# Sample's GLA heads nine pairs apart, their outputs two pairs later, output projection over six pairs, entering states loaded behind the gate slab

## What was changed

The sample's four GLA heads start nine pairs apart instead of ten, and the outputs of the first three are put two pairs later. The output projection's eight pieces stand on six pairs, and the norm, the first query, its score and the selection of block 32 stand on pairs of their own from s + 51 to s + 61. The second query and the selection of block 33 move into the places that the rule of all other blocks gives. On the queue of the weight loads, each head's entering state is loaded after the gate slab instead of ahead of it.

```diff
--- before.py
+++ after.py
@@ -107,7 +107,7 @@
     plan.put("act", exps, "exps_of", g)
 
 
-def gla_head(plan, z, h, b):
+def gla_head(plan, z, h, b, late=0):
     plan.put("pe", b, "la", z, h)
     plan.put("act", b + 1, "la", z, h)
     plan.put("pe", b, "qk", z, h, 0)
@@ -127,6 +127,7 @@
     plan.put("pe", b + 7, "update", z, h)
     plan.put("dve", b + 9, "att", z, h)
     plan.put("dve", b + 10, "states", z, h)
+    b += late
     plan.put("pe", b + 9, "out", z, h)
     plan.put("act", b + 10, "out", z, h)
     plan.put("dve", b + 12, "out", z, h)
@@ -185,7 +186,7 @@
     p.put("pe", s + 120, "tokens", 0, 1)
     p.put("act", s + 120, "tokens", 0, 1)
     for g in range(3, BLOCKS):
-        if g not in (4 * PH, 4 * PH + 1):
+        if g != 4 * PH:
             select(p, g, 8 * g - 10, 8 * g - 8, 8 * g - 6, 8 * g - 5)
     s = 2 * W
     p.put("act", s, "drain", 1, 0)
@@ -201,23 +202,22 @@
     p.put("pe", s + 5, "z", 1)
     p.put("dve", s + 7, "z", 1)
     for h in range(HEADS):
-        gla_head(p, 1, h, s + 6 + 10 * h)
+        gla_head(p, 1, h, s + 6 + 9 * h, 2 if h < HEADS - 1 else 0)
     for n in range(C):
-        p.put("pe", s + 48 + n, "gla_out", 1, n)
+        p.put("pe", s + 45 + 3 * n // 4, "gla_out", 1, n)
     for j in range(4):
-        p.put("dve", s + 48 + 2 * j + 1 + 3, "gla_out", 1, j)
+        p.put("dve", s + 45 + 3 * (2 * j + 1) // 4 + 2, "gla_out", 1, j)
     for t in (1, 2):
-        norm(p, t, 3, s + 57, s + 57, s + 58, s + 60, s + 59)
-    queries(p, 1, 1, 0, s + 61, s + 61, s + 61, 0)
-    p.put("pe", s + 61, "tokens", 1, 1)
-    p.put("act", s + 61, "tokens", 1, 1)
-    select(p, 4 * PH, s + 63, s + 63, s + 63, s + 63)
+        norm(p, t, 3, s + 51, s + 51, s + 53, s + 54, s + 54)
+    queries(p, 1, 1, 0, s + 54, s + 55, s + 56, 0)
+    select(p, 4 * PH, s + 58, s + 59, s + 60, s + 61)
+    p.put("pe", s + 56, "tokens", 1, 1)
+    p.put("act", s + 56, "tokens", 1, 1)
+    queries(p, 1, 1, 1, s + 58, s + 59, s + 60)
 
     s = 4 * W
-    queries(p, 1, 1, 1, s - 1, s, s + 1, 0)
-    select(p, 4 * PH + 1, s + 2, s + 3, s + 4, s + 5)
     for h in range(2, PH):
-        b = s + 2 + 4 * (h - 2)
+        b = s - 2 + 4 * (h - 2)
         queries(p, 1, 1, h, b, b + 1, b + 2)
     p.put("pe", s + 36, "tokens", 2, 1)
     p.put("act", s + 36, "tokens", 2, 1)
@@ -558,7 +558,7 @@
             sp.dma_start(keys[:, :], keys_t[:, 1, :]).then_inc(keys_in, 16)
             weights(ITEM["wq", 1, 0, 0], ITEM["gla_qk", 1, 0])
             for h in range(HEADS):
-                weights(ITEM["gla_qk", 1, h], ITEM["gla_g", 1, h])
+                weights(ITEM["gla_qk", 1, h], ITEM["gla_g", 1, h] + 1)
                 if h == 0:
                     sp.wait_ge(sem("xt_ev0"), 4)
                     wait_filled(sp, "query", 1, 0, PH - 1)
@@ -566,7 +566,6 @@
                     sp.wait_ge(sem("state1"), 6 * h)
                     wait_filled(sp, "out", 1, h - 1)
                 sp.dma_start(G[1]["s0"], state_gla[:, h].rearrange("d k v -> k d v")).then_inc(s0_in, 16)
-                weights(ITEM["gla_g", 1, h], ITEM["gla_g", 1, h] + 1)
             weights(ITEM["gla_out", 1, 0], len(ITEMS))
             for t in range(NT):
                 a, b = SPAN[STREAM[t]]
```

## The computation

```python
def gla_dir(q, k, v, log_a, s0):                 # chunks of 64 tokens, both directions
    ...
    q_in, k_in, k_st = q * jnp.exp(bcum), k * jnp.exp(-bcum), k * jnp.exp(blast - bcum)
    att = jnp.where(mask, jnp.einsum('bhnik,bhnjk->bhnij', q_in, k_in), 0.0)
    u = jnp.einsum('bhnck,bhncv->bhnkv', k_st, v)
    ...                                          # s_in: scan s = g_n * s + u_n over the chunks from s0
    o = att @ v + q_in @ s_in

def gla_mixer(xm, p, s0):
    ...
    o = o * lax.rsqrt(jnp.mean(o * o, axis=-1, keepdims=True) + EPS) * norm_g
    out = (jax.nn.silu(g) * o) @ w_out

def peer(xm, wq, k1, k2, u_tab, v_tab):
    q = (xm @ wq)                                # per head: two halves against 128 keys each
    v1, i1 = lax.top_k(s1, 16); v2, i2 = lax.top_k(s2, 16)
    sc, pos = lax.top_k(all 256 sums v1 + v2, 16); eid = take(i1 * 128 + i2, pos)
    gate = jax.nn.softmax(sc)
    act = gelu(einsum('td,thkd->thk', x, u_tab[eid]))
    return einsum('thk,thkd->td', gate * act, v_tab[eid])
```

## The kernel as it stood

| | before |
|---|---|
| median of 3 runs | 2421.26 us (2418.36 to 2422.37) |
| profiled execution, its own time | 2420.63 us |
| span of the profile | 2418.8 us |
| TensorE busy, share of the span | 1695.2 us, 70% |
| VectorE busy | 1538.6 us, 64% |
| GpSimd busy | 874.1 us, 36% |
| ScalarE busy | 708.9 us, 29% |
| gathered by the software queue | 806.54 MB, 80.6% of 16 engines' span |
| moved in all | 938.76 MB, mean 388 GB/s |
| mean granted TensorE clock | 0.840 of full speed |

### Profiler output for the unedited kernel

How to read it: one execution, slowest core, us unless ns; L and a number is a source line. 1 busy time by engine, 2 the same in 40 slices (tenths; PEclk the granted TensorE clock), 3 DMA queues, 4 the chain that set the end, 5 groups by cost and what they waited for, 6 DMA issues and landing times.

```text
span 2418.8 us, 27650 instructions
## 1 busy us (share of the span) xinstructions
PE 1695.2 (70%) x9932; PEld 826.3 (34%) x9932; DVE 1538.6 (64%) x3960; ACT 708.9 (29%) x1733; POOL 874.1 (36%) x785
## 2 busy tenths in 40 slices
PE   5999588865667666757675788988687655556555
PEld 1444355531233223423331344545354211211112
DVE  2335556667776777666666776775576676767663
ACT  2260222221343334322212444532332212221212
POOL 2000234344444434333444423333243444444440
PEclk9999799888888788778877889999899778776786
DMA  8884499999999999999999999999699999999994
GB/s 309 347 316 172 175 421 421 417 421 421 421 421 421 417 421 411 391 422 420 421 421 421 408 394 407 411 414 421 274 421 422 421 421 421 419 421 421 416 422 164
DMA packets 134632, 938.76 MB, mean 388 GB/s; under 512 B 15008, under 2 KB 20512, under 8 KB 20832
## 3 DMA queue, kind: packets, MB, share of 16 engines
q0 software_dynamic: 111024, 806.54, 80.6%
q1 hardware_dynamic: 22752, 127.62, 13.4%
q10 hardware_dynamic: 720, 2.84, 0.3%
HBM read 934.30 MB, written 2.63 MB: 387 GB/s over the span
## 4 chain that ended last, share of the span: by engine, by line
DMA 43%; PE 34%; DVE 12%; issue 4%; ACT 4%; POOL 3%; SPq 0%; POOLq 0%; DVEq 0%; ACTq 0%
DMA arena<-in_peer_uv,idx 41%; PE psum L1229 14%; DVE arena L1551 5%; PE psum L944 4%; PE psum L978 3%; POOL arena L609 3%; PE psum L1068 2%; PE psum L911 2%; PE psum L1145 2%; PE psum L1058 1%; ACT diag L883 1%; DMA wbuf<-in_ada_w 1%; PE psum L1017 1%; PE psum L1182 1%; PE psum L1124 1%
## 5 line engine op out<-in xcount | busy, mean ns | idle before, releaser
L609 POOL DMA_INDIRECT arena<-in_peer_uv,idx x768 | 861.2, 1121 | 1488.7 <-PE psum L1229 1033.8
L1229 PE MATMUL psum<-arena,diag 64*64 64x512 f32 x6144 | 943.1, 754 | 518.3 <-ACT diag L883 483.6
L1551 DVE SCALAR_TENSOR_TENSOR arena<-arena,xtok 128x1024 f32<-128x1024 f32 x768 | 933.6, 1225 | 585.1 <-DMA arena<-in_peer_uv,idx 577.0
L1229 PEld LDWEIGHTS psum<-arena,diag 64*64 64x64 f32 x6144 | 277.0, 166 | 1048.2 <-issue 1041.8
L877 ACT ACTIVATE gelu<-dots 128x4 f32<-128x4 f32 x192 | 39.4, 205 | 1282.0 <-DVE arena L1551 1281.9
L883 ACT ACTIVATE diag<-ident,wts 128x64 f32<-128x64 f32 x768 | 213.0, 338 | 80.4 <-DVE wts L1564 80.0
L978 PE MATMUL psum<-arena,wbuf 128*128 128x256 f32 (+1 forms) x1024 | 199.2, 352 | 6.3 <-ACT arena L645 6.3
L978 PEld LDWEIGHTS psum<-arena,wbuf 128*128 128x128 f32 x1024 | 167.8, 206 | 71.2 <-issue 56.4
L877 ACT ACT_TABLE_LOAD x75 | 96.2, 1283 | 1.3
L1068 PE MATMUL psum<-wbuf,arena 128*128 128x256 f32 x384 | 91.0, 391 | 6.2 <-DMA wbuf<-in_gla_w_in 6.2
L1068 PEld LDWEIGHTS psum<-wbuf,arena 128*128 128x128 f32 x384 | 72.2, 193 | 35.1 <-issue 16.2
(11 more groups left out here) (226 smaller groups left out, 1621.3 us busy)
## 6 DMA issues: line engine op xcount, KB each, us to landing
wbuf<-in_peer_wq SPq DMA_DIRECT2D x24, 1024.0 KB, 9.2
wbuf<-in_gla_w_in SPq DMA_DIRECT2D x24, 1024.0 KB, 9.3
arena<-in_ada_w SPq DMA_DIRECT2D x17, 1024.0 KB, 7.5
wbuf<-in_ada_w SPq DMA_DIRECT2D x16, 1024.0 KB, 9.2
arena<-in_peer_uv,idx POOLq DMA_INDIRECT x768, 15.1
keys<-in_ada_w SPq DMA_DIRECT2D x8, 1024.0 KB, 8.1
wbuf<-in_gla_w_out SPq DMA_DIRECT2D x8, 1024.0 KB, 10.1
score_p<-in_ada_w SPq DMA_DIRECT2D x7, 1024.0 KB, 7.0
```

The source lines that it names most:

```text
L609: pool.indirect_dma_start(row[n % RS], None, rows_of, bass.IndirectOffsetOnAxis(ap=rows[:, j:j + 1], axis=0)).then_inc(row_in[n % RS], 16)
L1229: mm = pe.matmul(acc[a][i * CH:(i + 1) * CH, cc], diag[m % TOPK % DS][r, :], row[m % RS][r, D + half * 512:D + (half + 1) * 512], start=first,
L1551: dve.scalar_tensor_tensor(row[n % RS][:, 0:D], row[n % RS][:, 0:D], 1.0, x_of[t], ALU.mult, ALU.mult, accum_out=dots[i2][:, i:i + 1]).the ...
```

## Forecast, written ahead of the run

The prediction took the transfers to bound the kernel where the change acts. From 2421 us it took off the 21 us gap and left 4 us of it in place: 2421 - 21 + 4 = 2404 us, range 2396 to 2416.

## On the chip

Run time stayed within half a per cent, down by 0.42%.

| | before | after |
|---|---|---|
| median | 2421.26 us (2418.36 to 2423.03, 7 runs) | 2411.67 us (2407.44 to 2413.67, 7 runs) |
| ratio, after to before | | 0.9958, 95% interval 0.9948 to 0.9967 |
| profiled execution, its own time | 2420.63 us | 2407.44 us |
| span | 2418.8 us | 2405.4 us |
| TensorE, VectorE, ScalarE, GpSimd busy | 1695.2, 1538.6, 708.9, 874.1 us | 1695.1, 1538.7, 710.3, 875.9 us |

The kernel became 9.6 us faster (2421.26 - 2411.67), 0.42%. Every engine does the same work and the same bytes move, so the difference lies in order and waits, and the windows show it in when the transfers run. The profiled execution of after is the shortest of its seven runs; of the 13.4 us between the two spans a part lies ahead of the changed stretch and behind it.

What follows compares the result with a forecast made beforehand.

Steps and rivals of the forecast that it cites:

- the place of the loss, its size and its remedy: Between 1700 and 1750 us, 21 us of transfer time lost to GpSimd's wait for block 32's index flag; choose its experts earlier.
- the 15 us that were forecast: Block 32's index moves from pair 63 to pair 60, so its flag comes roughly 15 us earlier, while block 31's gathers are in flight.
- the heads can stand nine pairs: In the GLA heads, TensorE waits 12.80 us for gathered rows inside one head; a shorter head takes back about 5 us.
- the late outputs spare TensorE the wait on the states: At the GLA heads, the later outputs also spare TensorE a wait on the states; no size given.
- 4 us left over: Projection, norm, queries and score share about 16 pairs, TensorE holding ring rows during the norm; about 4 us of gap stays.
- The way to a slower time that the prediction named: Queue empties at each head and the norm; five empty spells of 7 us against 21 us give 2435 us; slower, chance 0.06.

## Looking back

### Why the prediction was right in its direction and its range, and which steps failed

The time came out at 2411.67 us, faster, inside the range of 2396 to 2416 us, and 7.7 us above the 2404 us named. The forecast counted on 17 us of gain, and 9.6 us came. Of its steps the place of the loss, its size and its remedy were right; two others failed and one term was too small, all on the slow side, and only the width of the range took them in.

**Main cause.** The change is faster because block 32's index flag is set while the last block's gathers are still in flight. GpSimd's wait for the flag went from 27.4 to 1.2 us, and the stretch from 1700 to 1750 us from 244 to 422 GB/s, which is 21 us of transfer time. The first gather behind the flag started at 1706.68 instead of 1723.78 us, 17 us earlier, near the 15 us that were forecast. With the two selections alone put back into their old pairs, and the rest of the change kept, the kernel took 2421.91 us against 2418.93 us before, and GpSimd waited 23.6 us for the flag. The step of the prediction that put the loss and its size there was right.

**Failed: the heads can stand nine pairs.** The prediction took a row of 12.80 us for a time in which TensorE waited for gathered rows inside a head, let the shorter head take 5 us of it, and so put the price of the heads at nothing. That row is a gather of the kernel before, from its issue to its landing, and no wait of TensorE. The window over those 12.80 us in the kernel before (columns: its us, busy us of TensorE, its weight loads, VectorE, ScalarE and GpSimd, clock, DMA share, GB/s) shows it at work:

```profile
1533.22:1546.02 12.80, 9.76 (x78) 5.66 (x76) 7.17 (x20) 5.03 (x9) 7.11 (x6) 1.00 1.01 423
```

TensorE's one wait that began in them stands in the timeline (start us, us, what, and in brackets the idle time before and its releaser):

```profile
1548.08 1.22 PE L1104 MATMUL psum<-xtok 64*128 64x256 f32 x2 [5.09 <-DVE score_s L1404]
```

TensorE worked for 9.76 of the 12.80 us. Its wait was 5.09 us, for VectorE's attention of the head, which stood behind the dot products of those rows; and from 1550 to 1600 us TensorE was busy for all 50.00 us. So this head had about as much idle time as the change takes away, and none of it where the next head starts. There, at head 3 of the changed kernel, TensorE stood 4.6 us for head 2's states, ahead of a pair's own matmuls, and the stretch from 1550 to 1600 us fell from 418 to 372 GB/s, 5.4 us. With the heads' part of the change alone (nearer heads, late outputs, entering states loaded later) the kernel took 2425.85 us against 2418.93 us before, ratio 1.0023. With only the states moved ahead of the choice of ids on VectorE, that stretch came back to 404 GB/s; the ratio went from 0.9958 to 0.9942, with intervals that overlap.

**Failed: the late outputs spare TensorE the wait on the states.** The wait moved rather than went. Over the four heads (1370 to 1640 us) TensorE stood 10.1 us for the states ahead of the outputs before, and 7.4 us ahead of the next heads' first matmuls after; with the outputs alone put back it was 6.5 us, ahead of the outputs again. The next head's first matmul has to wait because it takes over a PSUM bank that VectorE reads in the update of the states (for the plan hands out banks in the order in which pieces are opened). Yet the late outputs, a side remark without a price in the prediction, are needed: with them alone put back, the ratio was 0.9997 and the time 2420.14 us against 2419.96 us before, though the flag was in time. The five stretches of 50 us from 1400 to 1650 us then lost 22.6 us instead of 12.7 us. Why they pay stays open between two effects that one edit moves together: the output's matmuls leave the pair in which the next head starts, and the pieces take the banks in another order. So with the heads nine pairs apart the earlier flag and the later outputs are both needed, and neither of them left a gain without the other.

**Mis-sized: 4 us left over.** The prediction kept 4 us of the 21 us gap for the crowded tail; 11.4 us of it did not come back (21.0 - 9.6). The norm alone cost 5.5 us (375 GB/s from 1650 to 1700 us), and the head's hole came on top. The mechanism was foreseen, TensorE holding ring rows while the norm goes through ScalarE, but the size was not: TensorE stood 15.8 us for the norm's modulation, which the first query needs, ahead of the matmuls of the 54th pair of that tile, whose diagonals (the weights they need) were ready 11.6 us before they ran. With the first query's first half one pair later, and nothing else moved, that stretch rose to 402 GB/s; the ratio was 0.9944, with an interval that overlaps that of the change.

With the measured terms of these three stretches the sum is 2421.3 - 21.0 + 5.4 + 5.5 = 2411.2 us. The way to a slower time that the prediction named, a queue that empties at the heads and again at the norm, is what took half of the gain back; in this trace it came as two holes of some 5.5 us, not five of 7 us.

That TensorE can't overtake its own wait is what turns it into a loss: no matmul ran from the start of the modulation to its end. The Trainium skill says so in "PSUM — Partial Sum Buffer", section "Engine vs sequencer instructions": matmuls start and complete in program order. The trace agrees, with the 11.6 us for which ready work stood behind the query: 6.2 us of them are the modulation, and 5.3 us the query's own matmuls.

Of the parts of the change, the entering states' place behind the gate slab was not tried by itself. The traces of the kernels before and after list no wait of TensorE or VectorE for those loads in this part. An earlier selection with the heads still ten pairs apart was not tried either.

### What to carry to other kernels

Where a ring of buffers feeds a saturated queue, look first at the waits that hold back the instruction that frees a slot: put side work that waits behind the matmuls that free slots, not ahead of them, and price it by the time from "ready" to "freed". Before you tighten a schedule, read the slack of an engine from that engine's own idle time, and by its place in the engine's order. Here 12.80 us read as slack were a transfer under way, the engine's own wait was 5.09 us, and a wait of 4.6 us in the wrong place cost 5.4 us of transfers. And when a piece is moved away from a wait, look up who takes over its buffer next, for the wait may go along.

### What the runs showed of the hardware

A wait on TensorE cost more than its length here. After the 15.8 us at the norm the 16 matmuls of the first query's half took 5.28 us, and the same 16 matmuls for the second half 3.65 us; the window from 1670 to 1680 us of the kernel after shows a granted clock of 0.50, the next one 0.89, and the one from 1690 us 1.00.

```profile
1670.00:1680.00 10.00, 1.01 (x3) 0.86 (x4) 6.64 (x14) 7.42 (x21) 0.16 (x1) 0.50 1.01 422
1680.00:1690.00 10.00, 10.00 (x51) 6.91 (x53) 0.31 (x2) 0.17 (x1) 1.88 (x2) 0.89 0.57 219
1690.00:1700.00 10.00, 10.00 (x77) 5.79 (x70) 8.95 (x33) 3.36 (x10) 6.29 (x5) 1.00 0.99 390
```

0.50 and 1.00 are the two levels, 1.2 and 2.4 GHz, that the Trainium skill names in "TensorE: Matmul & The Clock Gate", Part 1; the rows agree with it. The first two rows also show how late the damage appears: with GpSimd all but idle and no slot free, the transfers still ran at 422 GB/s, and the hole, 219 GB/s, came in the next 10 us.
